# Reciprocal roots of the norms: from two ScalarE activations to one GpSimd power

### What is the reference?

```python
def rmsnorm(x, g):
    x32 = x.astype(jnp.float32)
    y = x32 * lax.rsqrt(jnp.mean(x32 * x32, axis=-1, keepdims=True) + EPS)
    return (y * g.astype(jnp.float32)).astype(x.dtype)

def head_groupnorm(o):
    mu = jnp.mean(o, axis=-1, keepdims=True)
    var = jnp.mean(jnp.square(o - mu), axis=-1, keepdims=True)
    return (o - mu) * lax.rsqrt(var + EPS)

# trunk_layer
    h = rmsnorm(x, norm1) * (1 + scale1) + shift1
    proj = h @ w_in
    ...
    o, s_f, s_b = bidir_retention(qh, kh, vh, gamma_f, gamma_b, s0_f, s0_b)
    o = head_groupnorm(o).transpose(0, 2, 1, 3).reshape(B, L, RET_WIDTH).astype(x.dtype)
    y_ret = (jax.nn.silu(g) * o) @ w_ret_o
    ...
    mix = jax.nn.sigmoid(g_ret) * y_ret + jax.nn.sigmoid(g_hy) * y_hy
    x = x + gate1 * (mix @ w_out)
    h2 = rmsnorm(x, norm2) * (1 + scale2) + shift2
    a, bgt = jnp.split(h2 @ w_ffn_in, 2, axis=-1)
    x = x + gate2 * ((jax.nn.silu(a) * bgt) @ w_ffn_out)
# at the end
y = rmsnorm(x, final_g)
```

### Which lines change?

The nine RMS norms keep one ScalarE operation, the mean plus epsilon, copied out of the sums by Identity with scale and bias; GpSimd then raises that 128x512 tile to the power -0.5, with a column of -0.5 broadcast as the second operand. The six group-norm roots go to GpSimd altogether, as an addition of epsilon and a power on 128x8. VectorE waits for GpSimd where it waited for ScalarE. As GpSimd now has work in the late stages, its late weight loads, with the same waits in the same order, become stages of ORDER.

```diff
@@ -206,7 +206,7 @@
     o += spread(proj("k", "a") + proj("v", "a"), late[22:]) + [("mod2",)]
     dense = proj("q", "a") + proj("q", "b") + proj("sg", "a") + proj("sg", "b") + proj("k", "c") + proj("v", "c")
     o += [("s0",)] + spread(dense, chain_order())
-    o += spread(proj("q", "c") + proj("sg", "c"), output_order("a"))
+    o += [("load", "gates", 1)] + spread(proj("q", "c") + [("load", "wo")] + proj("sg", "c"), output_order("a"))
     def merge(t):
         out = []
         for oc in range(8):
@@ -218,15 +218,15 @@
         return [("rms2", t)] + [("h2", t, k) for k in range(8)]
     o += spread(merge("a"), output_order("b") + prompt_states_order()[:6], upto=14) + wout("a")
     o += spread(spread(merge("b"), norm2("a"), upto=8), 3 * [("pause",)] + prompt_states_order()[6:] + output_order("c"), upto=25)
-    o += wout("b")
-    o += spread(merge("c"), norm2("b"), upto=9) + wout("c")
+    o += [("load", "ffn", 0)] + wout("b")
+    o += spread(merge("c"), norm2("b"), upto=9) + [("load", "ffn", 1)] + wout("c") + [("load", "ffn_out", i) for i in range(4)]
     def ffn1(t):
         return [("fa", t, ch) for ch in range(22)]
     def ffn2(t):
         return [("f2", t, oc) for oc in range(8)]
     def last(t):
         return [("rmsf", t)] + [("yf", t, oc) for oc in range(8)]
-    o += spread(ffn1("a"), norm2("c"), upto=9) + ffn2("a")
+    o += spread(ffn1("a"), norm2("c") + [("load", "ffn_out", 4)], upto=10) + ffn2("a")
     o += spread(ffn1("b"), last("a")) + ffn2("b")
     o += spread(ffn1("c"), last("b")) + ffn2("c") + last("c")
     return o
@@ -319,7 +319,7 @@
     A2 = SM[:, 368:384].rearrange("p (a b) -> p a b", a=8)
     G1 = SM[:, 384:400].rearrange("p (a b) -> p a b", a=8)
     EPSC = SM[:, 400:401]; pfq = SM[:, 401:402]; nsgn = SM[:, 402:403]
-    lg = SM[:, 403:411]
+    lg = SM[:, 403:411]; HALFC = SM[:, 411:412]
     KE = SM[:, 416:440].rearrange("p (a b) -> p a b", a=6)
     KX = SM[:, 448:472].rearrange("p (a b) -> p a b", a=6)
     STEP = SM[:, 464:472]; LINK = SM[:, 472:480]
@@ -928,19 +928,12 @@
                 act.wait_ge(G.sem, G["sq", t, max(1, k - 2)])
             act.activation(out=NSQ[t][k % 2], in_=XT[t][:, k, :], func=AF.Square).then_inc(A.sem, 1); A("sq", t, k)
 
-        def root(name, t, ps, rs):
-
-            table("natural_log_exp_and_others")
+        def mean(name, t, rs):
             act.wait_ge(P.sem, P[("ss", t, 7) if (name, t) in (("rms", "a"), ("rms", "b")) else (name, t)])
-            act.activation(out=rs, in_=ps, func=AF.Ln, bias=EPSC, scale=1.0 / D).then_inc(A.sem, 1); A("ln", name, t)
+            if (name, t) == ("rms", "b"):
+                act.wait_ge(P.sem, P["ada", 0])
+            act.activation(out=rs, in_=B[name, t], func=AF.Identity, bias=EPSC, scale=1.0 / D).then_inc(A.sem, 1); A("mean", name, t)
             B.emptied("act", name, t)
-            act.wait_ge(A.sem, A["ln", name, t])
-            act.activation(out=rs, in_=rs, func=AF.Exp, scale=-0.5).then_inc(A.sem, 1); A(name, t)
-
-        def rms(t):
-            if t == "b":
-                act.wait_ge(P.sem, P["ada", 0])
-            root("rms", t, B["rms", t], NRS[t])
 
         def h(t, k):
             act.wait_ge(V.sem, V["hx", t, k])
@@ -1074,13 +1067,6 @@
             act.copy(out=ST[2 * s + (d == "b")], in_=heads(B["ckv", s, d, 0])).then_inc(A.sem, 1); A("cst", s, d)
             B.emptied("act", "ckv", s, d, 0)
 
-        def rstd(t, p):
-            table("natural_log_exp_and_others")
-            act.wait_ge(V.sem, V["bn", t, 2 * p + 1])
-            act.activation(out=RST, in_=MV[:, :, 1], func=AF.Ln, bias=EPSC, scale=1.0).then_inc(A.sem, 1); A("gln", t, p)
-            act.wait_ge(A.sem, A["gln", t, p])
-            act.activation(out=RST, in_=RST, func=AF.Exp, scale=-0.5).then_inc(A.sem, 1); A("rstd", t, p)
-
         def on(t, c):
             if c % 2 == 0:
                 act.wait_ge(V.sem, V["nmr", t, c // 2])
@@ -1125,10 +1111,11 @@
         act.wait_ge(L_cst.sem, L_cst["all"])
         act.activation(out=SM[:, 176:192], in_=cond, func=AF.Silu).then_inc(A.sem, 1); A("scf")
         act.wait_ge(V.sem, V["ones"])
-        stages = dict(z=z, decay=decay, win=win, eo=eo, sums=sums, kd=kd, sq=sq, rms=rms, h=h, hu=hu, cv=cv, trp=trp, trc=trc, fwd=fwd, inv2=inv2, cfwd=cfwd,
+        stages = dict(rms=lambda t: mean("rms", t, NRS[t]), rms2=lambda t: mean("rms2", t, RS2), rmsf=lambda t: mean("rmsf", t, RS2),
+                      z=z, decay=decay, win=win, eo=eo, sums=sums, kd=kd, sq=sq, h=h, hu=hu, cv=cv, trp=trp, trc=trc, fwd=fwd, inv2=inv2, cfwd=cfwd,
                       tables=tables, s0=s0, q=proj("q", QT), k=proj("k", KT), v=proj("v", VT), sg=proj("sg", SG, AF.Silu), kv=kv, ckv=ckv,
-                      rstd=rstd, on=on, gate=gate, wo=lambda t, oc: square("x1", t, X1, oc), rms2=lambda t: root("rms2", t, B["rms2", t], RS2), h2=h2, fa=fa,
-                      f2=lambda t, oc: square("x2", t, X2, oc), rmsf=lambda t: root("rmsf", t, B["rmsf", t], RS2))
+                      on=on, gate=gate, wo=lambda t, oc: square("x1", t, X1, oc), h2=h2, fa=fa,
+                      f2=lambda t, oc: square("x2", t, X2, oc))
         for stage, *args in ORDER:
             if stage in stages:
                 stages[stage](*args)
@@ -1243,7 +1230,7 @@
 
         def hx(t, k):
             if k == 0:
-                v.wait_ge(A.sem, A["rms", t])
+                v.wait_ge(G.sem, G["rms", t])
                 v.wait_ge(V.sem, V["a1"])
             x = XT[t][:, k, :]
             v.scalar_tensor_tensor(out=x, in0=x, scalar=A1[:, k, GROUP[t]:GROUP[t] + 1], in1=NRS[t], op0=ALU.mult, op1=ALU.mult).then_inc(V.sem, 1); V("hx", t, k)
@@ -1436,7 +1423,7 @@
             ins.then_inc(V.sem, 1); V("bn", t, c)
 
         def rstd(t, p):
-            v.wait_ge(A.sem, A["rstd", t, p])
+            v.wait_ge(G.sem, G["rstd", t, p])
             v.scalar_tensor_tensor(out=NMR, in0=MV[:, :, 0], scalar=-1.0, in1=RST, op0=ALU.mult, op1=ALU.mult).then_inc(V.sem, 1); V("nmr", t, p)
 
         def got(t, c):
@@ -1492,7 +1479,7 @@
 
         def h2(t, k):
             if k == 0:
-                v.wait_ge(A.sem, A["rms2", t])
+                v.wait_ge(G.sem, G["rms2", t])
                 v.wait_ge(L_x1[t].sem, L_x1[t][7])
             v.scalar_tensor_tensor(out=X1[:, k, :], in0=X1[:, k, :], scalar=A2[:, k, GROUP[t]:GROUP[t] + 1], in1=RS2, op0=ALU.mult, op1=ALU.mult).then_inc(V.sem, 1); V("h2", t, k)
 
@@ -1515,10 +1502,11 @@
 
         def yf(t, oc):
             if oc == 0:
-                v.wait_ge(A.sem, A["rmsf", t])
+                v.wait_ge(G.sem, G["rmsf", t])
             v.scalar_tensor_tensor(out=X2[oc], in0=X2[oc], scalar=fgc[:, oc:oc + 1], in1=RS2, op0=ALU.mult, op1=ALU.mult).then_inc(V.sem, 1); V("yf", t, oc)
 
         v.memset(ONESF, 1.0).then_inc(V.sem, 1); V("onesf")
+        v.memset(HALFC, -0.5).then_inc(V.sem, 1); V("halfc")
         v.memset(EPSC, EPS).then_inc(V.sem, 1); V("eps")
         v.memset(ONESB, 1.0).then_inc(V.sem, 1); V("ones")
         v.wait_ge(L_cst.sem, L_cst["all"])
@@ -1576,6 +1564,18 @@
                 pool.wait_ge(P.sem, P["ss", *before])
             pool.tensor_tensor(out=NSQ[t][k % 4], in0=XT[t][:, k, :], in1=XT[t][:, k, :], op=ALU.mult).then_inc(G.sem, 1); G("sq", t, k)
 
+        def root(name, t, rs):
+            pool.wait_ge(A.sem, A["mean", name, t])
+            if (name, t) == ("rms", "a"):
+                pool.wait_ge(V.sem, V["halfc"])
+            pool.tensor_tensor(out=rs, in0=rs, in1=HALFC.to_broadcast([128, 512]), op=ALU.pow).then_inc(G.sem, 1); G(name, t)
+
+        def rstd(t, p):
+            pool.wait_ge(V.sem, V["bn", t, 2 * p + 1])
+            pool.tensor_scalar(out=RST, in0=MV[:, :, 1], scalar1=EPS, scalar2=None, op0=ALU.add).then_inc(G.sem, 1); G("veps", t, p)
+            pool.wait_ge(G.sem, G["veps", t, p])
+            pool.tensor_tensor(out=RST, in0=RST, in1=HALFC.to_broadcast([128, 8]), op=ALU.pow).then_inc(G.sem, 1); G("rstd", t, p)
+
         def diag(ch):
             if ch == 0:
                 pool.wait_ge(L_idn.sem, L_idn["all"])
@@ -1622,6 +1622,11 @@
         def half_gates(i):
             pool.dma_start(out=WGR[i], in_=weights(win_d, 3584 + i * 512, 512)).then_inc(L_gr[i].sem, 16); L_gr[i]("all")
             pool.dma_start(out=WGH[i], in_=weights(win_d, 4608 + i * 512, 512)).then_inc(L_gh[i].sem, 16); L_gh[i]("all")
+
+        def ffn_in(half, cb):
+            w = 512 if cb < 5 else 256
+            dst = (F1B if half else F1A)[cb]
+            pool.dma_start(out=dst, in_=weights(wf1_d, half * DFF + cb * 512, w)).then_inc(L_f1[half][cb].sem, 16); L_f1[half][cb]("all")
 
         def load(what, i=None):
             if what == "ada":
@@ -1643,9 +1648,40 @@
             elif what == "wro":
                 pool.wait_ge(V.sem, V["cprod", 1, 1])
                 pool.dma_start(out=WRO, in_=wro_d.rearrange("(k p) n -> p k n", p=128)).then_inc(L_wro.sem, 16); L_wro("all")
-            elif what == "gates":
```

(76 more changed lines are left out.)

### What does the profiler show before the change?

The page is one execution under the profiler, slowest core; times in us unless marked ns, Lnnn a source line. Parts: engine busy times, 40 slices in busy tenths (PEclk is TensorE's granted clock), DMA queues, the critical chain, the costliest instruction groups (busy, mean ns, idle before and its releaser), DMA issues.

```text
span 1021.6 us, 14587 instructions; the slowest of 8 cores (1010.2 to 1021.6 us)
## 1 busy us (share of the span) xinstructions
PE 911.9 (89%) x4750; PEld 425.4 (42%) x4750; DVE 460.3 (45%) x868; ACT 373.2 (37%) x644; POOL 156.3 (15%) x262
## 2 busy tenths in 40 slices
PE   3586999999867939988989799999999999999995
PEld 0233344545423414544534344444444444444442
DVE  4777444554326604665567565532222222322323
ACT  1645445544632304555435534242112111131111
POOL 4345453222443100010000020200000000000000
PEclk9886899999979969998999899999999999999997
DMA  9991410326659291177223179999410002100022
GB/s 193 199 147 59 149 63 22 114 42 83 83 66 163 39 147 22 42 123 125 78 89 93 32 150 192 166 193 164 84 45 18 31 21 73 42 12 31 31 80 95
DMA packets 76913, 91.98 MB, mean 90 GB/s; under 512 B 3016, under 2 KB 54920, under 8 KB 76586
## 3 DMA queue, kind: packets, MB, share of 16 engines
q0 software_dynamic: 50032, 45.88, 32.3%
q1 hardware_dynamic: 26810, 45.18, 13.8%
HBM read 121.19 MB, written 15.73 MB: 134 GB/s over the span
## 4 chain that ended last, share of the span: by engine, by line
PE 78%; DVE 8%; DMA 5%; ACT 4%; issue 4%; POOL 1%; DVEq 0%; SPq 0%; ACTq 0%; POOLq 0%
PE ps L836 22%; PE ps L847 11%; PE ps L790 8%; PE ps L530 5%; PE ps L677 5%; DMA arena<-w_ada 5%; PE ps L817 4%; PE ps L806 3%; PE ps L499 3%; PE ps L599 3%; PE ps L670 2%; PE ps L512 1%; PE ps L614 1%; PE ps L627 1%; DVE arena L1176 1%
## 5 line engine op out<-in xcount | busy, mean ns | idle before, releaser
L836 PE MATMUL ps<-arena 128*128 128x512 bf16 x1056 | 228.9, 379 | 0.0
L836 PEld LDWEIGHTS ps<-arena 128*128 128x128 bf16 x1056 | 103.3, 98 | 125.6 <-issue 1.7
L1504 DVE TENSOR_TENSOR arena<-ps,arena 128x512 bf16<-128x512 f32 x66 | 45.7, 692 | 165.0 <-PE ps L836 165.0
L847 PE MATMUL ps<-arena 128*128 128x512 bf16 x528 | 114.4, 379 | 0.0
L790 PE MATMUL ps<-arena 128*128 128x512 bf16 x384 | 92.9, 398 | 1.9 <-ACT arena L1103 1.9
L1121 ACT ACTIVATE arena<-ps 128x512 f32<-128x512 f32 x66 | 39.3, 595 | 146.9 <-PE ps L836 146.5
L1110 ACT ACTIVATE arena<-arena 128x512 f32<-128x512 f32 x48 | 30.2, 630 | 142.7 <-DVE arena L1480 123.7
L1480 DVE SCALAR_TENSOR_TENSOR arena<-ps,sm,arena 128x512 f32<-128x512 f32 x48 | 36.0, 751 | 98.6 <-PE ps L847 86.0
L847 PEld LDWEIGHTS ps<-arena 128*128 128x128 bf16 x528 | 51.6, 98 | 62.3
L677 PE MATMUL ps<-arena 128*128 128x512 bf16 x288 | 69.5, 392 | 1.6 <-DVE arena L1312 1.6
L530 PE MATMUL ps<-arena 128*128 128x512 bf16 x288 | 69.2, 393 | 0.0
(11 more groups left out here) (224 smaller groups left out, 1277.8 us busy)
## 6 DMA issues: line engine op xcount, KB each, us to landing
arena<-w_in POOLq DMA_DIRECT2D x11, 1024.0 KB, 20.5
arena<-w_f POOLq DMA_DIRECT2D x10, 1024.0 KB, 29.8
arena<-w_ada POOLq DMA_DIRECT2D x16, 512.0 KB, 7.7
arena<-xT SPq DMA_DIRECT2D x3, 2048.0 KB, 19.8
arena<-xT SPq DMA_DIRECT2D x24, 256.0 KB, 5.0
x1s<-arena SPq DMA_DIRECT2D x24, 256.0 KB, 7.5
arena<-x1s SPq DMA_DIRECT2D x24, 256.0 KB, 2.7
yT<-arena SPq DMA_DIRECT2D x24, 256.0 KB, 2.0
```

The costliest lines, as they stand in the source:

```text
L836: ins = pe.matmul(ps, lhsT=w[cb][:, k, c:c + 128], rhs=HT[t][:, k, :], start=k == 0, stop=k == 7)
L847: ins = pe.matmul(ps, lhsT=WF2[k][:, oc * 128:(oc + 1) * 128], rhs=UT[:, k, :], start=k == 0, stop=k == 21)
L1504: v.tensor_tensor(out=UT[:, ch, :], in0=B["fb", t, ch], in1=SA[ch % 2], op=ALU.mult).then_inc(V.sem, 1); V("ut", t, ch)
```

### What were the times without the change?

| what | value |
|---|---|
| time, median of 3 (lowest to highest) | 1025.3 us (1022.63 to 1025.85) |
| the profiled execution: time, span of its slowest core | 1023.39 us, 1021.6 us |
| TensorE busy | 911.9 us, 89% of the span |
| VectorE busy | 460.3 us, 45% |
| ScalarE busy | 373.2 us, 37% |
| GpSimd busy | 156.3 us, 15% |
| chain that ended last | TensorE 78%, VectorE 8%, DMA 5%, ScalarE 4%, issue 4%, GpSimd 1% |

### Did it help?

The edit cost 67.2% of the run time.

The kernel took 1715.06 us (1712.01 to 1764.23, four runs) against 1025.57 us before: 1.672 times as long, 95% interval 1.667 to 1.677, or 690 us more.

What follows compares the result with a forecast made beforehand. From about 570 us to the end TensorE was taken to set the pace. Terms: -3.0 (table loads) + 4.4 (tail) + 3.0 (second norms) + 1.0 (last block's first norm) = +5.4 us, about 1031 us, range 1020 to 1060.

Steps and rivals of the forecast that it cites:

- the price of the power: 128x512 power on GpSimd: about 5 us, four times the 1.26 us lower bound, ten times not excluded.
- the tail: Scaled copy and power replace logarithm (0.70 us) and exponential (0.64 us), with nothing to hide the power: +4.4 us.
- how many powers lie on the path: Powers charged: the tail +4.4 us, second norms of the first two token blocks 1.5 us each, last block's first norm +1 us.
- the second norms of blocks a and b: First two token blocks: VectorE waits in order for the root between products TensorE needs; 1.5 us each.
- the first norm of block c: Last token block: this norm holds up GpSimd's edge copies, +1 us.
- the loads that go: Late-stage table loads around the norms' logarithm and exponential: 2.5 us off the path, perhaps 0.5 us more from loads elsewhere.
- The group-norm powers: Small powers on GpSimd, taken as even with the 0.31 and 0.22 us that they replace.
- the placed weight loads: GpSimd's late weight loads keep their waits: 0 us.
- case for a gain: Power hardly above 1.26 us, tail loses 0.6 us, nothing stalls, table loads pure gain; chance of faster by over 0.3%: 0.20.

### Why was the prediction wrong?

**The main cause: one 128x512 power on GpSimd takes 81.9 us, and each of the nine stops the kernel.** The change made the kernel 690 us slower (1025.6 to 1715.1 us). With these nine powers alone replaced by multiplications over the same operands (which leaves out the root), 81.9 us became 1.04 us each and the kernel took 1023.5 us; the ratio to the kernel before, run again beside it, was 0.9994 (0.9981 to 1.0007). So the nine powers carry the whole loss.

**The step that failed was the price of the power.** The forecast of 1031 us, with a range from 1020 to 1060, took a power to cost about 5 us: four times the 1.26 us of GpSimd's two-input operation of the same shape, with ten times not excluded. The trace has 65 times. The direction (slower) was right, but the size was missed by two orders: 5.4 us forecast, 690 us measured. In the tail, where the forecast had the path right, it charged 4.4 us; there a power of 81.95 us stands where an exponential of 0.64 us stood. The argument that "a power needs several such steps" had no measured row under it, and the worst case was drawn from the same row as the estimate, so the range was no more than the guess made wider.

The Trainium skill's page "GPSIMD Engine Reference", in "3.1 Elementwise — side-by-side cycle accounting", gives about 2.6 cycles an element for a `tensor_tensor` operation, measured on an addition; at the 1.2 GHz of its "1. Specifications" 512 columns are an estimate of 1.1 us by that page. The trace agrees for the multiplication (1.04 us) and the addition (1.27 us). The power, issued as the same kind of instruction, took 81.9 us, so here the page's figure does not carry over to it, and the measurement decides.

**The second step that failed was how many powers lie on the path.** Besides the tail, the forecast charged 1.5 us each at the second norms of blocks a and b, where VectorE waits for the root between products that TensorE needs, and 1 us at the first norm of block c. It gave the other five (the first norms of a and b, the second norm of c, the final norms of a and b) no term and no reason. All nine are on the chain. TensorE's long waits at the three places that were charged were 83.0, 78.4 and 67.4 us. At the five without a term they were 78.3, 78.2, 75.0, 68.9 and 69.2 us, 370 us together. While those five powers ran, TensorE had 5 to 15 us of work each; so by an estimate from these figures powers of 5 us would have cost little there, and the empty terms weigh because the price was wrong.

For the final norm of block b the trace shows why: the power ran from 1440.4 to 1522.4 us. VectorE stood at that block's output product, and the products of the next block's feed-forward stage stand behind it in VectorE's order. TensorE had 14.8 us of work that needed none of them and then waited 69 us. More work stood in its list, but behind matmuls that wait for those products, and an engine that walks a fixed list could not reach it. So the slack is how far TensorE gets before it needs the next result from the engine that stands, not the length of the stage around the norm. TensorE's eight long waits are 67 to 83 us each and sum to 598 us; with the 82 us in the tail, that is 680 of the 690 us.

**The granted clock adds little.** TensorE's mean granted clock fell from about 0.95 to 0.77 of 2.4 GHz, since it is 0.50 (the level of 1.2 GHz) where TensorE stands still, as in the 82 us of the last power. But TensorE's busy time rose only from 911.9 to 920.9 us, 9 us. The low mean is a mark of the waiting, not its cause.

**The table loads gave nothing that can be measured.** The forecast credited 3 us for the loads that go, although TensorE's waits that it read beside two of them sum to 1.9 us. With multiplications for the large powers, table loads fell from 26 to 3 and ScalarE's busy time from 373.2 to 334.6 us, yet the ratio was 0.9994. Two effects stand against each other in the traces: TensorE's wait for the gate activation behind a table load shrank from 1.9 to 0.4 us, while its waits for the group norm's normalised rows grew by 3.7 us (6.9 to 9.0 and 1.1 to 2.7 us). The group-norm powers and the placed weight loads came with that run, so what the table loads are worth alone is not shown. The forecast's case for a gain, a power hardly dearer than 1.26 us with the table loads as pure gain, comes by its own terms, from the 1025.3 us before, to 1025.3 - 3.0 + 0.6 = 1022.9 us, not to the "1022 us or a little less" that it named. The run with multiplications is close to that case, and it shows no measurable gain.

**The group-norm powers are not even with what they replace.** The forecast called them even. An addition of 0.24 us and a power of 1.67 us on 128x8 replaced 0.30 and 0.21 us on ScalarE, 1.4 us more for each of six. This is too small to show in the time: with the RMS norms back on ScalarE and these small powers and the placed loads kept, the kernel took 1025.25 us, 1.0013 of before (0.9994 to 1.0031).

**The placed weight loads cost nothing that can be measured.** The forecast put 0, and that run, with the RMS norms back on ScalarE, bears it out for the loads and the small powers together (1.0013). What the one or the other does alone was not run.

### What carries over to other kernels?

Price an operation by a row of the same operation on the same engine; if there is none, the range must not be a small multiple of the nearest other operation. Moving work to an idle engine helps only if the engine does it about as fast, because the engines that walk the same fixed list wait for it; here VectorE and, behind it, TensorE did. 38 us less work on ScalarE, off the path, bought nothing here. On GpSimd a power over 8 columns cost 1.7 us and one over 512 columns 82 us, so here only shapes with few columns can go there.

### What did the runs show of the hardware?

A power on GpSimd took 1.668 us for 128x8, 81.935 us for 128x512 and 81.930 us for 1x512: 0.159 us for each column more between 8 and 512, and at 512 columns the same over one partition as over 128. The three sizes do not show what the engine does inside, and only the exponent -0.5 on f32 was run. All 128 rows of these sums are equal, but raising only one of them saves nothing on the power.

The power's time hardly varies: the nine lay between 81.915 and 81.950 us, while VectorE did between 0 and 5.3 us of work in those stretches and the DMA share lay between 0.00 and 0.59.
